# A hybrid mixer and mixture-of-experts block on one core: fewer and differently grouped matmuls, a new order at the router, and quarter-chunk loads for the last expert

## The chip, the core and the metric

The kernel runs on one core of a Trainium2 chip. The metric is the time of one execution on the device, in microseconds (us), as the median of several runs.

## The reference

256 tokens of width 1024 pass through a mixer with two parallel head groups, and then through 32 experts of which each token takes four. All is float32.

```python
h  = x + concat(ssd(n1(x)), mlstm(n1(x))) @ w_out      # 16 SSD heads of 64, 8 mLSTM heads of 128
# SSD:   y[t] = sum_(s<=t) (C[t].B[s]) * exp(sum of a over s+1..t) * dt[s] * x[s]
# mLSTM: scores q[t].k[s] * exp(G[s] - max), causal, divided by a denominator
# both from proj = n1(x) @ w_in, w_in being 1024 x 6688; w_out is 2048 x 1024
logits = n2(h) @ w_router + b_router                   # 32 experts
top_val, top_idx = top_k(logits, 4); gates = softmax(top_val)
# for each expert e, on the tokens that chose it:
hh  = xn @ w_gate_up[e] + b_gate_up[e]                 # 1024 x 2048
act = (clip(hh[:, 1024:], -7, 7) + 1) * g * sigmoid(1.702 * g)   # g = min(hh[:, :1024], 7)
y   += gate * (act @ w_down[e] + b_down[e])            # 1024 x 1024
return rms_norm(h + y)
```

## The kernel before

The mixer multiplies in a split form: each operand is a rounded high part and the rest, and three matmuls make a product (`split_product`); ScalarE (ACT) makes the high part of a weight unit and VectorE (DVE) the rest. By-channel units come first, then twelve by-token units between which the 16 SSD heads and the 8 mLSTM heads are worked off, then the output projection of eight units for two tiles of 128 tokens, then the router. Each expert takes 64 token slots: a one-hot matrix gathers its tokens on TensorE (PE), gate-and-up and down products run as two column tiles of 64 rows side by side, and a scatter adds the result to four PSUM banks. An expert's weights are 12.58 MB in six chunks of 2.1 MB, which one queue loads in a fixed order into nine buffers; a buffer's load waits until the last reader of its old content is done, and the first experts' buffers are those of the mixer. The scatter of one expert, and the gather of the next but one, stand between the gate-and-up and the down products of an expert.

Of the kernel before, what the change touches and what calls it, by code (L numbers as in the profile page):

```python
# [69 lines left out]
CYCLE = 3  # L70
LOOPS = 9
# [23 lines left out]
def hybrid_block(nc, x_d, norm_mix_w, w_in, conv_w, conv_b, dt_bias, a_log, d_skip, ssm_norm_w,  # L95
# [7 lines left out]
    with ctx:  # L103
# [8 lines left out]
        with (nc.sbuf_tensor("ringr", [P, SLOTS, SLOTW], f32r) as ringr,  # L112
              nc.sbuf_tensor("smallr", [P, KT, 32], f32r) as small_lo,
              nc.sbuf_tensor("xl", [P, KT, T], f32r) as xl,
              nc.sbuf_tensor("negG_lo", [H_LSTM, T], f32r) as negG_lo,
              nc.sbuf_tensor("mix_hi", [P, KT, T], f32r) as mix_hi,
              nc.sbuf_tensor("mix_lo", [P, KT, T], f32r) as mix_lo,
              nc.sbuf_tensor("bias", [P, 3, 512], f32r) as bias):
            pass
# [3 lines left out]
        negG = sb("negG", [H_LSTM, T])  # L123
# [6 lines left out]
        negG_hi = sb("negG_hi", [H_LSTM, T], f32r)  # L130
        identr = sb("identr", [H_LSTM, H_LSTM], f32r)
# [13 lines left out]
        nmr = convf[0:1, D:2 * D]  # L145
        xy = sb("xy", [P, 2 * TT * D])
# [27 lines left out]
        negm = sb("negm", [P, P], bf16)  # L174
# [17 lines left out]
        XS, YS, HS, FS = 0, 6, 12, 18  # L192
        junk = csig[:, :, :].rearrange("p a (b d) -> p a b d", b=2)
        ls = sb("ls", [P, 6, TT, H_LSTM])
        dsp = sb("dsp", [P, 7, TT * NS])
        dtt = sb("dtt", [P, TT, H_SSM])
        at = sb("at", [P, TT, H_SSM])
        r0 = sb("r0", [P, H_SSM])
# [5 lines left out]
        XT = convf[:, 0:512]  # L204
# [8 lines left out]
        Pm = decf[:, 0:TT * SL].rearrange("p (t s) -> p t s", t=TT)  # L213
# [20 lines left out]
        hT_banks = [B[2:4], B[4:6]]  # L234
# [9 lines left out]
        s_piece = [sem(f"last_chunk_piece{q}") for q in range(3)]  # L244
        used = sem("chunks_used")
# [12 lines left out]
        s_pj, s_pe, s_pa, s_raw, s_cv, s_cs, s_cd = (sem(n) for n in (  # L258
            "proj_psum", "channels_evicted", "tokens_evicted", "first_tap_ready", "conv_sum", "conv_sigmoid",
            "conv_done"))  # L260

        s_xsp, s_xse, s_cbp, s_cbe, s_seg, s_dec, s_m, s_y, s_yev = (sem(n) for n in (
            "xs_psum", "xs_evicted", "cb_psum", "cb_evicted", "seg_psum", "ssd_decay", "ssd_weights",
            "ssd_y_psum", "ssd_y_evicted"))
# [4 lines left out]
        s_zs, s_yg, s_yr, s_nsq, s_osg, s_lr, s_lm, s_hln, s_mxp, s_mxh, s_mxe, s_woh, s_wol, s_ou, s_ha, s_op, s_h = (sem(n) for n in (  # L269
            "z_sigmoid", "y_gated", "y_rms", "num_squares", "o_sigmoid", "head_variance", "head_rms", "hlstm_ready",  # L270
            "mixed_psum", "mixed_high", "mixed_low", "w_out_high", "w_out_low", "w_out_units_used", "h_ssm_added", "out_proj_psum", "h_ready"))
# [6 lines left out]
        s_P, s_Pg, s_xg, s_XT, s_gu, s_g, s_sig, s_gs, s_act, s_pt, s_ptg, s_atp, s_aT, s_dnb, s_dn, s_os, s_sca0, s_sca = (  # L278
            sem(n) for n in ("P_ready", "Pg_sel_ready", "gathered_psum", "XT_ready", "gate_up_psum", "gate_clipped",
# [23 lines left out]
        def is_item(m, n):  # L303
            return isinstance(m, int) and m == n

# [30 lines left out]

        tile_cols = (slice(0, P), slice(P, 2 * P))
# [14 lines left out]
        def _(sp):  # L352
# [43 lines left out]
            def buffer_released(m, c):  # L396
# [7 lines left out]
                elif is_item(m, SECOND) and c == 1:  # L404
                    sp.wait_ge(s_op, 2)
# [12 lines left out]
            def load_last_chunk():  # L418

                m, c = NE - 1, CPE - 1  # L420
# [24 lines left out]
            for m in range(SECOND + 1 + CYCLE * LOOPS, NE):  # L445
                for c in range(CPE - (m == NE - 1)):
                    load_chunk(m, c)
            load_last_chunk()
# [17 lines left out]
        def _(pool):  # L466
# [14 lines left out]
            diagonal(negm[:, :], ALU.is_ge, -BIG, -1, [[1, P]])  # L481
# [21 lines left out]
            G.memset(gates[:, 5, :], 1.0)  # L503
            G.memset(v1[:, :, :, HD_LSTM:VW], 1.0).then_inc(c_consts, 1)
# [22 lines left out]
        def _(ac):  # L527
# [11 lines left out]
            def w_high(u):  # L539
# [5 lines left out]
                S.activation(w_hi[u % NHB], unit(ring, u), ACT.Copy).then_inc(s_wh, 1)  # L545
# [22 lines left out]
            for i in range(NQK):  # L568
# [26 lines left out]
                if i == NCH + 10:  # L595
                    ac.wait_ge(s_gh, 1)
                    S.activation(gates[:, 6, :], gates[:, 4, :], ACT.Exp, scale=-1.0).then_inc(s_em, 1)
                    S.activation(identr[:, :], ident[0:H_LSTM, 0:H_LSTM], ACT.Copy)
                    S.activation(negG_hi[:, :], negG[:, :], ACT.Copy).then_inc(s_ngh, 1)

            ac.wait_ge(s_gte, 1)

            def by_token_tile(n):

                quarter, bank = n % 4, B[6 + n % 2]
                if n + 2 < N_IN * 2 - NQK // 2:
                    w_high(NQK // 2 + n + 2)
                ac.wait_ge(s_pj, NQK + n + 1)
                if n < 4:
                    for t in range(TT):  # L610
                        ins = S.activation(v1[:, t, 2 * quarter:2 * quarter + 2, 0:HD_LSTM],
                                           bank[:, t * UW:(t + 1) * UW].rearrange("p (h d) -> p h d", h=2), ACT.Copy)
                    ins.then_inc(s_pa, 1)
                else:
                    S.activation((z, og)[n // 4 - 1][:, :, quarter * UW:(quarter + 1) * UW],
                                 bank[:, :].rearrange("p (t n) -> p t n", t=TT), ACT.Copy).then_inc(s_pa, 1)
# [16 lines left out]
            def mixed(r):  # L633
                ac.wait_ge(s_mxp, r + 1)
                for c in (2 * r, 2 * r + 1):
                    ins = S.activation(mix_hi[:, c % KT, :], B[6 + r % 2][:, (c % 2) * T:(c % 2 + 1) * T], ACT.Copy,
# [59 lines left out]
            ac.wait_ge(s_nfw, 16)  # L696
            for t in range(TT):
                ac.wait_ge(s_hTp, 2 * t + 2)
                for j in range(4, KT):
                    S.activation(hT[:, j, t * P:(t + 1) * P], hT_banks[t][1][:, (j - 4) * P:(j - 3) * P], ACT.Copy,  # L700
                                 scale=nfw[:, j:j + 1]).then_inc(s_hTa, 1)
                link(S.activation(decf[:, 0:D], xp[:, t, :], ACT.Square, accum_out=st[:, HS + t:HS + t + 1]))
                rms(st[:, HS + 2 + t:HS + 3 + t], st[:, HS + t:HS + t + 1]).then_inc(s_rm3, 1)
# [6 lines left out]
            def expert(m):  # L710
# [6 lines left out]
                ac.wait_ge(s_dn, m + 1)  # L717
                S.activation(outS, outb[:, :], ACT.Copy).then_inc(s_os, 1)  # L718

            with ac.Fori(0, NE) as n:  # L720
                expert(n)
            ac.wait_ge(s_tab, 1)
# [18 lines left out]
        def _(ve):  # L741
            link = chain(ve, c_dve)

            def transposed(dst, bank, t, wgt, done):

                V.tensor_tensor(dst[:, 0:4, t * P:(t + 1) * P], bank[:, :].rearrange("p (j t) -> p j t", j=4),
                                wgt[:, 0:4].unsqueeze(2).broadcast_to([P, 4, P]), ALU.mult).then_inc(done, 1)
# [18 lines left out]
            def w_low(u):  # L766

                ve.wait_ge(s_wh, u + 2)
                V.tensor_tensor(unit(ringr, u), unit(ring, u), w_hi[u % NHB], ALU.subtract).then_inc(s_wl, 1)  # L769
# [47 lines left out]
            def lstm_gates():  # L817
# [6 lines left out]
                V.tensor_scalar(negG[:, :], gates[:, 3, :], -1.0, None, ALU.mult)  # L824
# [23 lines left out]
            def gates_by_token():  # L848
                ve.wait_ge(s_gtp, 1)
                V.tensor_copy(agT[:, :, :, :].rearrange("p a t h -> p (a t h)"), B[5][:, 80:112])  # L850
                V.tensor_copy(r0[:, :], B[5][:, 64:80]).then_inc(s_gte, 1)
# [19 lines left out]
            for i in range(NCH, NQK):  # L871
# [18 lines left out]
                if i == I_CB:  # L890
                    cb_masked(0)
                    cb_masked(1)
            ve.wait_ge(s_cbe, 2)
            ve.wait_ge(s_xse, 4)
            for h in range(H_SSM):
                ve.wait_ge(s_dec, h + 1)
                V.tensor_tensor(dec[:, h % 3, :], dec[:, h % 3, :], cbm[:, h // 8, :], ALU.mult).then_inc(s_m, 1)
                if h % 2:
                    w_low(NQK // 2 + h // 2 + 2)
                if h % 8 == 7:  # L900
                    half = h // 8
                    ve.wait_ge(s_y, h + 1)
                    for t in range(TT):
# [10 lines left out]
            def mixed_low(r):  # L914

                ve.wait_ge(s_mxh, r + 1)
                for c in (2 * r, 2 * r + 1):
                    ins = V.scalar_tensor_tensor(mix_lo[:, c % KT, :], B[6 + r % 2][:, (c % 2) * T:(c % 2 + 1) * T],
# [9 lines left out]
            for h in range(0, H_LSTM, 2):  # L928
# [4 lines left out]
                if h == H_LSTM - 2:  # L933
                    w_out_low(0)
                    mixed_low(0)
                if h == 6:
# [45 lines left out]
            w_out_low(5)  # L982
            gated(2)
            gated(3)
            mixed_low(5)
# [3 lines left out]
            ve.wait_ge(s_ou, 4)  # L989
            for t in range(TT):  # L990
# [5 lines left out]
                w_out_low(6 + t)  # L996
                mixed_low(6 + t)

            def choose(t):

                ve.wait_ge(s_op, t + 1)
                ve.wait_ge(s_ha, t + 1)
                for half in range(2):
                    cs = slice(2 * half, 2 * half + 2)
                    ins = V.tensor_tensor(xn[t][:, cs, :, :],
                                          B[(4, 0)[t] + half][:, :].rearrange("q (c p i) -> q c p i", c=2, i=2),
                                          x[:, t, half * 512:(half + 1) * 512].rearrange("q (c p i) -> q c p i", c=2, i=2),
                                          ALU.add)
                ins.then_inc(s_h, 1)
                ve.wait_ge(s_hTp, 2 * t + 1)  # L1010
                transposed(hT, hT_banks[t][0], t, nfw, s_hTv)
# [576 lines left out]
```

## Time and profile before

| | before |
|---|---|
| time, median of 3 (lowest to highest) | 1216.46 us (1214.8 to 1223.19) |
| profiled execution: time, span | 1216.37 us, 1214.5 us |
| PE busy | 1169.9 us (96%) |
| DVE busy / ACT busy | 336.1 us (28%) / 265.2 us (22%) |
| DMA | 442.58 MB, mean 364 GB/s over the span |
| one expert on PE, start of gate-and-up to the next | 28.57 us |
| a gather on PE, one expert | 3.52 us |
| spacing of split matmuls, 256 columns / 512 columns | 0.12 us / 0.227 us |
| last gate-and-up chunk, issue to the start of its products | 36.68 us |

Busy is the time in which an engine works; PE is busy nearly all the time in the mixer and in the expert stage. The granted clock of PE is at full speed in all slices of the page. From slice 9 on the DMA engines are busy in nine tenths or more of each slice at 399 to 430 GB/s.

### The profile page before, as it was taken

Reading aid. Unit: us, or ns where it says so; the run is one execution under the profiler, and the core shown is the slowest. Engines: PE = TensorE matmul, PEld = TensorE weight load, DVE = VectorE, ACT = ScalarE, POOL = GpSimd, SP = SyncE. Lnnn points to the kernel's source line nnn. Section 1 sums busy time; section 2 is a strip of 40 time slices with the busy share of each in tenths; the row PEclk is TensorE's granted clock in tenths of the full one; section 3 lists DMA queues with packets and bytes.
Section 4 is the critical chain, followed back from the end, with each engine's and each line's share of the span. In section 5 each row is a group of like instructions: output and inputs, shape, how many; then the busy total and the mean of one; then the engine's idle time right before and its main releaser. Section 6 shows DMA issues by size and latency. Waiting matters only on the chain.

```text
span 1214.5 us, 15735 instructions
## 1 busy us (share of the span) xinstructions
PE 1169.9 (96%) x6591; PEld 634.0 (52%) x6591; DVE 336.1 (28%) x599; ACT 265.2 (22%) x428; POOL 36.5 (3%) x64
## 2 busy tenths in 40 slices
PE   7999999999999999999999999999999999999996
PEld 6899999875444444444444444444444444444442
DVE  5886535664121121111111111112212111111112
ACT  5564455731111111111111111111111111111112
POOL 2330101000000000000000000000000000000000
PEclk9999999999999999999999999999999999999999
DMA  7744333549999999999999999999999999999994
GB/s 233 280 156 142 139 115 120 209 185 399 408 427 427 429 426 430 428 428 430 426 430 429 427 429 430 427 430 428 428 430 427 430 430 427 429 428 428 429 425 200
DMA packets 50236, 442.58 MB, mean 364 GB/s; under 512 B 7693, under 2 KB 9817, under 8 KB 25754
## 3 DMA queue, kind: packets, MB, share of 16 engines
q1 hardware_dynamic: 49738, 440.78, 87.1%
q0 software_dynamic: 464, 1.31, 0.3%
q8 instruction: 26, 0.43, 0.1%
q14 instruction: 8, 0.07, 0.0%
HBM read 441.02 MB, written 1.05 MB: 364 GB/s over the span
## 4 chain that ended last, share of the span: by engine, by line
PE 72%; DMA 3%; ACT 2%; DVE 1%; issue 0%; DVEq 0%; ACTq 0%
PE bank L1443 53%; PE bank L1437 9%; PE bank L1527 5%; DMA ring<-in_w_gate_up_dram 3%; PE bank L1448 2%; ACT conv L716 2%; PE bank L1501 1%; PE bank L1495 1%; PE bank L1162 0%; PE bank L1164 0%; PE bank L1163 0%; PE bank L1372 0%; DVE ringr L926 0%; DVE xy L1131 0%; PE bank L1151 0%
## 5 line engine op out<-in xcount | busy, mean ns | idle before, releaser
L1443 PE MATMUL bank<-ring,conv 128*64 128x512 f32 x2064 | 456.6, 594 | 12.0 <-ACT conv L716 10.6
L1443 PEld LDWEIGHTS bank<-ring,conv 128*64 128x64 f32 x2064 | 144.9, 137 | 294.3 <-issue 282.3
L1074 DVE TENSOR_SCALAR conv<-bank 128x512 f32<-128x512 f32 x32 | 22.1, 692 | 653.5 <-PE bank L1443 653.5
L1162 PE MATMUL bank<-ringr 128*128 128x256 f32 x416 | 120.5, 290 | 4.6 <-POOL ringr L507 2.8
L1437 PE MATMUL bank<-dec,xp 128*128 128x64 f32 x1024 | 117.9, 273 | 0.0
L1437 PEld LDWEIGHTS bank<-dec,xp 128*128 128x128 f32 x1024 | 116.9, 192 | 0.8 <-DVE dec L1057 0.8
L712 ACT ACTIVATE conv<-conv 128x512 f32<-128x512 f32 x32 | 20.2, 630 | 436.8 <-DVE conv L1074 436.8
L1162 PEld LDWEIGHTS bank<-ringr 128*128 128x128 f32 x416 | 80.6, 194 | 5.5 <-POOL ringr L507 3.0
L1443 PE MATMUL bank<-qk,conv 128*64 128x512 f32 x336 | 76.7, 598 | 4.5 <-ACT conv L716 4.5
L1443 PE MATMUL bank<-xy,conv 128*64 128x512 f32 x336 | 75.7, 592 | 0.0
L1443 PE MATMUL bank<-vz,conv 128*64 128x512 f32 x336 | 75.7, 592 | 0.0
L718 ACT ACTIVATE conv<-bank 128x512 f32<-128x512 f32 x32 | 19.1, 597 | 230.6 <-PE bank L1443 230.6
L1527 PE MATMUL bank<-conv,dec 64*128 64x512 f32 x256 | 63.6, 615 | 0.7 <-ACT conv L718 0.7
L1163 PE MATMUL bank<-xl,ringr 128*128 128x256 f32 x224 | 64.1, 286 | 0.0
L1164 PE MATMUL bank<-ringr 128*128 128x256 f32 x224 | 64.1, 286 | 0.0
L769 DVE TENSOR_TENSOR ringr<-ring,ringr 128x2048 fp32r<-128x2048 f32 x23 | 54.4, 2369 | 24.2 <-ACT ringr L545 24.2
L1163 PE MATMUL bank<-ringr 128*128 128x256 f32 x192 | 54.3, 283 | 0.0
L1164 PE MATMUL bank<-ringr,xl 128*128 128x256 f32 x192 | 54.3, 283 | 0.0
L1443 PEld LDWEIGHTS bank<-xy,conv 128*64 128x64 f32 x336 | 24.5, 137 | 47.6 <-issue 47.6
L545 ACT ACTIVATE ringr<-ring 128x2048 fp32r<-128x2048 f32 x25 | 47.7, 1909 | 6.8 <-DMA ring<-in_w_in_dram 6.8
L1443 PEld LDWEIGHTS bank<-vz,conv 128*64 128x64 f32 x336 | 24.1, 137 | 48.0 <-issue 48.0
L1443 PEld LDWEIGHTS bank<-qk,conv 128*64 128x64 f32 x336 | 22.3, 136 | 47.6 <-issue 40.0
(287 smaller groups left out, 1094.0 us busy)
## 6 DMA issues: line engine op xcount, KB each, us to landing
ring<-in_w_gate_up_dram SPq DMA_DIRECT2D x85, 2048.0 KB, 23.0
ring<-in_w_down_dram SPq DMA_DIRECT2D x43, 2048.0 KB, 24.4
xy<-in_w_gate_up_dram SPq DMA_DIRECT2D x21, 2048.0 KB, 24.5
ring<-in_w_in_dram SPq DMA_DIRECT2D x12, 2048.0 KB, 7.9
vz<-in_w_gate_up_dram SPq DMA_DIRECT2D x11, 2048.0 KB, 22.3
qk<-in_w_gate_up_dram SPq DMA_DIRECT2D x11, 2048.0 KB, 20.9
qk<-in_w_down_dram SPq DMA_DIRECT2D x10, 2048.0 KB, 24.0
vz<-in_w_down_dram SPq DMA_DIRECT2D x10, 2048.0 KB, 25.4
```

The source lines that it names most:

```text
L545: S.activation(w_hi[u % NHB], unit(ring, u), ACT.Copy).then_inc(s_wh, 1)
L712: S.activation(sig, gmin, ACT.Sigmoid, scale=ALPHA).then_inc(s_sig, 1)
L716: S.activation(actT, hg[:, :], ACT.Copy).then_inc(s_aT, 1)
L769: V.tensor_tensor(unit(ringr, u), unit(ring, u), w_hi[u % NHB], ALU.subtract).then_inc(s_wl, 1)
L1074: V.tensor_scalar(gmin, hg[:, :], LIMIT, None, ALU.min).then_inc(s_g, 1)
L1162: mm(out, lhs_hi, rhs_hi, start=start, stop=False)
L1163: mm(out, lhs_hi, rhs_lo, start=False, stop=False)
L1164: return mm(out, lhs_lo, rhs_hi, start=False, stop=stop)
L1437: ins = mm(xb[:, j * SL:(j + 1) * SL], xp[:, t, j * P:(j + 1) * P], Pm[:, t, :], start=t == 0, stop=t == TT - 1)
L1443: ins = mm(bank[hf * SL:(hf + 1) * SL, :], lhsT[hf], rhs[hf], start=start, stop=stop)
L1448: return mm(bank[:, :], sel[:, :], bias[:, k, :], start=start, stop=False)
L1527: ins = mm(ybank[t][hf][:, :], PTg[rows, t, :], outS[rows, :], start=False, stop=last, skip_group_check=again)
```

## The change

The decay and product for the part that is carried from the first token tile into the second are no longer made head by head: two matmuls of 512 columns make it for eight heads each, and DVE multiplies and adds it. By-token units cover 512 columns and half of the rows instead of 256 columns and all rows. The mLSTM maxima take three matmuls of 384 columns per head instead of six. The router's weight is multiplied by the norm's weight ahead of time, the h tiles are added, transposed and evicted by halves, positions and the first gather go tile by tile. One gather serves two experts at 128 columns. The output projection's units 4 and 5 do both tiles in turn; the ring slot that waited for the fifth count of used units waits for the sixth, which now comes before units 6 and 7. The last expert's last gate-and-up chunk is loaded in four pieces with a semaphore each, and its output is copied out of PSUM by DVE.

```diff
-                    sp.wait_ge(*((s_ou, 2), (s_ou, 4), (s_ou, 5), (s_op, 2))[g - N_IN])
+                    sp.wait_ge(*((s_ou, 2), (s_ou, 4), (s_ou, 6), (s_op, 3))[g - N_IN])
...
--- before.py
+++ after.py
+            def load_in_pieces(m, c, pieces):
                 buffer_released(m, c)
                 b = expert_buffer(m, c)
+                src = wgu_v[m, c, :, :] if c < 4 else wdn_v[m, c - 4, :, :]
                 for q in range(4):
-                    done = s_piece[q] if q < 3 else full[b]
-                    sp.dma_start(buffers[b][:, q * D:(q + 1) * D],
-                                 wdn_v[m, 1, :, q * D:(q + 1) * D]).then_inc(done, 16)
...
+                    if m == NE - 1 and c in (3, CPE - 1):
+                        load_in_pieces(m, c, s_gpiece if c == 3 else s_piece)
+                    else:
+                        load_chunk(m, c)
...
-                S.activation(dec[:, h % 3, 0:2 * P], B[h % 2][:, 0:2 * P], ACT.Exp)
-                S.activation(dec[:, h % 3, 2 * P:3 * P], B[h % 2][:, 2 * P:3 * P], ACT.Exp,
-                             bias=r0[:, h:h + 1]).then_inc(s_dec, 1)
+                S.activation(dec[:, h % 3, 0:2 * P], B[h % 2][:, 0:2 * P], ACT.Exp).then_inc(s_dec, 1)
...
-                S.activation(outS, outb[:, :], ACT.Copy).then_inc(s_os, 1)
-            with ac.Fori(0, NE) as n:
+                if not is_item(m, NE - 1):
+                    ac.wait_ge(s_dn, m + 1)
+                    S.activation(outS, outb[:, :], ACT.Copy).then_inc(s_os, 1)
...
+            add_h(0, 0)
+            add_h(0, 1)
+            add_h(1, 0)
+            choose(0)
+            add_h(1, 1)
+            position_table(0)
+            for q in range(2):
+                ve.wait_ge(s_hTp, 4 + q)
+                V.tensor_copy(hT[:, 4 + 2 * q:6 + 2 * q, P:2 * P],
+                              hT_banks[1, 1][q][:, 0:2 * P].rearrange("p (j t) -> p j t", j=2)).then_inc(s_hTv, 1)
+            pick_tile((0, 1), 0).then_inc(s_P0, 1)
+            choose(1)
+            position_table(1)
+            pick_tile((0, 1), 1).then_inc(s_P, 1)
...
             swiglu(NE - 1)
+            ve.wait_ge(s_dn, NE)
+            V.tensor_copy(outS, outb[:, :]).then_inc(s_os, 1)
...
             def by_token(n):
-                i, u = NQK + n, NQK // 2 + n
+                u, c, lower_rows = NQK // 2 + n, n // 2, n % 2 == 0
                 unit_split(u)
-                bank_free(i)
                 for t in range(TT):
+                    if lower_rows and c == 0:
+                        pe.wait_ge(s_pe, NQK - 1 + t)
+                    elif lower_rows:
+                        pe.wait_ge(s_pa, 2 * c - 1 + t)
                     rows = slice(t * P, (t + 1) * P)
-                    for j in range(KT):
-                        ins = split_product(B[6 + i % 2][:, t * UW:(t + 1) * UW], xh[:, j, rows], xl[:, j, rows],
-                                            w_hi[u % NHB][:, j, :], unit(ringr, u)[:, j, :], j == 0, j == KT - 1)
+                    for k in range(4):
+                        j = 4 * (n % 2) + k
+                        ins = split_product(B[6 + t][:, :], xh[:, j, rows], xl[:, j, rows], high_unit(u)[:, k, :],
+                                            token_unit(ringr, u)[:, k, :], j == 0, j == KT - 1)
+                    if t == 0 and not lower_rows:
+                        ins.then_inc(s_pt0, 1)
                 ins.then_inc(s_pj, 1)
...
                 mm(bank[:, 0:P], a[:, 0, :], tri_le[:, :], start=True, stop=True)
-                mm(bank[:, P:2 * P], a[:, 1, :], tri_le[:, :], start=True, stop=True)
-                mm(bank[:, 2 * P:3 * P], at[:, 1, h:h + 1].broadcast_to([P, P]), tri_le[:, :],
-                   start=True, stop=True).then_inc(s_seg, 1)
...
-                mm(B[3][:, c:c + HD_SSM], w[:, 2 * P:3 * P], xd0, start=True, stop=False)
-                mm(B[3][:, c:c + HD_SSM], w[:, P:2 * P], xd1, start=False, stop=True).then_inc(s_y, 1)
+                mm(B[3][:, c:c + HD_SSM], w[:, P:2 * P], xd1, start=True, stop=True).then_inc(s_y, 1)
+            def carry(g):
+                mm(B[4 + g][:, :], cbm[:, g, 2 * P:3 * P], xe[:, g * 512:(g + 1) * 512], start=True,
+                   stop=True).then_inc(s_yo, 1)
...
+                if n == 1:
+                    pe.wait_ge(s_xe, 1)
+                    carry(0)
+                    carry(1)
...
-                selh = identr[:, h:h + 1].broadcast_to([H_LSTM, P])
-                mm(gb[:, 0:T], selh, negG_hi[:, :], start=True, stop=False)
-                mm(gb[:, 0:T], selh, negG_lo[:, :], start=False, stop=False)
-                mm(gb[:, 0:P], identb[:, :], negm[:, :], start=False, stop=True)
-                mm(gb[:, T:T + P], selh, negG_hi[:, P:T], start=True, stop=False)
-                mm(gb[:, T:T + P], selh, negG_lo[:, P:T], start=False, stop=False)
-                mm(gb[:, T:T + P], identb[:, :], negm[:, :], start=False, stop=True).then_inc(s_gb, 1)
+                selh = identr[:, h:h + 1].broadcast_to([P, P])
+                mm(gb[:, 0:3 * P], identb[:, :], negm[:, :], start=True, stop=False)
+                mm(gb[:, 0:3 * P], selh, negG_hi[:, :], start=False, stop=False)
+                mm(gb[:, 0:3 * P], selh, negG_lo[:, :], start=False, stop=True).then_inc(s_gb, 1)
...
             mix_transposes(1)
             pe.wait_ge(s_sc, H_LSTM)
-            for u in range(4):
+            for u in range(6):
                 if u in (1, 2):
                     mix_transposes(u + 1)
                 out_products(u, 0)
-                if u == 3:
+                if u >= 3:
                     mix_transposes(u + 1)
+                if u == 4:
+                    pe.wait_ge(s_ha, 1)
                 out_products(u, 1).then_inc(s_ou, 1)
-            for u in range(4, UO):
-                if u < UO - 1:
-                    mix_transposes(u + 1)
-                ins = out_products(u, 0)
-            ins.then_inc(s_op, 1)
-            pe.wait_ge(s_ha, 1)
-            for u in range(4, UO):
-                ins = out_products(u, 1)
-                if u == 5:
-                    ins.then_inc(s_ou, 1)
-                    pe.wait_ge(s_h, 1)
-                    pe.wait_ge(s_ha, 2)
-                    transpose_x(xp, 0, hT_banks[0], s_hTp)
-                if u == 6:
-                    router_logits(0)
-            ins.then_inc(s_op, 1)
...
+            mix_transposes(7)
+            out_products(6, 0)
+            out_products(7, 0).then_inc(s_op, 1)
...
+            pe.wait_ge(s_ha, 2)
+            out_products(6, 1, (0,))
+            out_products(7, 1, (0,)).then_inc(s_op, 1)
+            transpose_h(0, 0)
+            transpose_h(0, 1)
+            out_products(6, 1, (1,))
+            pe.wait_ge(s_wrn, 1)
+            pe.wait_ge(s_hTa, 1)
+            router_logits(0, range(4))
+            pe.wait_ge(s_hTa, 2)
+            router_logits(0, range(4, KT)).then_inc(s_lgp, 1)
+            transpose_h(1, 0)
+            out_products(7, 1, (1,)).then_inc(s_op, 1)
+            pe.wait_ge(s_hTa, 3)
+            router_logits(1, range(4))
+            pe.wait_ge(s_M, 1)
+            mm(posb[:, 64:96], tri_lt[:, :], mall[:, 0, 0:NE], start=True, stop=True).then_inc(s_pos, 1)
+            transpose_h(1, 1)
+            pe.wait_ge(s_hTv, 1)
+            router_logits(1, (4, 5))
+            pe.wait_ge(s_hTv, 2)
+            router_logits(1, (6, 7)).then_inc(s_lgp, 1)
+            pe.wait_ge(s_P0, 1)
+            for g in range(2):
+                gather_tile(g, 0, (xb, outb)[g])
+            pe.wait_ge(s_M, 2)
+            mm(posb[:, 96:128], ones[:, :], mall[:, 0, 0:NE], start=True, stop=False)
+            mm(posb[:, 96:128], tri_lt[:, :], mall[:, 1, 0:NE], start=False, stop=True).then_inc(s_pos, 1)
             residual(1, 0)
...
+            pe.wait_ge(s_P, 1)
+            for g in range(2):
+                gather_tile(g, 1, (xb, outb)[g]).then_inc(s_xg, 1)
...
+            def gather(p, g):
+                pe.wait_ge(s_P, p + 1)
+                for j in range(4):
+                    o = (4 * g + j) * P
                     for t in range(TT):
-                        ins = mm(xb[:, j * SL:(j + 1) * SL], xp[:, t, j * P:(j + 1) * P], Pm[:, t, :], start=t == 0, stop=t == TT - 1)
+                        ins = mm((xb, hu)[g][:, j * P:(j + 1) * P], xp[:, t, o:o + P], Pm[:, t, :],
+                                 start=t == 0, stop=t == TT - 1)
...
+                    pieces = in_pieces and c == 3
+                    if j % 2 == 0 and not pieces:
                         arrived(c)
                     w = weights(c)
-                    lhsT = XT[:, j * SL:(j + 1) * SL]
+                    lhsT = XT[j // 4][:, (j % 4) * P + k * SL:(j % 4) * P + (k + 1) * SL]
                     for bank, o in ((hg, 0), (hu, FF)):
                         o += (j % 2) * 2 * FF
+                        if pieces and o < 3 * FF:
+                            pe.wait_ge(s_gpiece[o // FF], 16)
+                        elif pieces:
+                            arrived(c)
                         ins = column_tiles(bank, [lhsT] * 2, [w[:, o:o + 512], w[:, o + 512:o + 1024]],
...
             def main_item(m):
                 n = number(m)
                 weights, arrived = (lambda c: buffers[expert_buffer(m, c)]), (lambda c: loaded(m, c))
-                gate_up(n, weights, arrived)
+                gate_up(n, pair_of(m), side(m), weights, arrived, in_pieces=is_item(m, NE - 1))
                 if is_item(m, FIRST):
+                    for c in range(4):
+                        residual(0, c)
                     pe.wait_ge(s_tab, 1)
                 else:
+                    if is_item(m, SECOND):
+                        for c in range(1, 4):
+                            residual(1, c)
                     scatter(n - 1)
                 transpose_gates()
-                if not is_item(m, NE - 1):
-                    gather(n + 2)
+                if not isinstance(m, int) or m < NE - 2:
+                    if side(m) == 1:
+                        pe.wait_ge(s_ucl, n + 1)
+                    gather(pair_of(m) + 1, side(m))
                 down(n, weights, arrived, in_pieces=is_item(m, NE - 1))
```

## Rows read from the trace of the kernel before

**Rows 1.** Busy us (and instructions) per engine, PE clock, DMA share, GB/s, by window.
```profile
core 0: us, PE busy (x) PEld busy (x) DVE busy (x) ACT busy (x) POOL busy (x), PEclk, DMA share, GB/s
...
240.00:260.00 20.00, 17.03 (x81) 13.46 (x80) 18.82 (x33) 7.91 (x11) 0.00 (x0) 1.00 0.59 239
...
600.00:900.00 300.00, 295.25 (x1516) 125.28 (x1514) 48.88 (x100) 36.78 (x52) 0.00 (x0) 1.00 1.01 428
```

**Rows 2.** The chain of waits near its end: start us, us, what.
```profile
1151.84 36.68 DMA ring<-in_w_gate_up_dram
1188.56 3.68 PE bank L1443 x16
```

**Rows 3.** Timeline of PE in the mLSTM heads: start us, us, instruction.
```profile
200.01 0.39 PE L1357 MATMUL bank<-vz,dec 128*128 128x129 f32 x2
200.24 0.39 PE L1358 MATMUL bank<-vz,dec 128*128 128x129 f32 x2
...
203.03 0.38 PE L1342 MATMUL bank<-negG_hi,identr 8*128 8x256 f32 x1
...
204.02 0.36 PE L1162 MATMUL bank<-ringr 128*128 128x256 f32 x1
```

More of the change, by code:

```diff
@@ L244, in hybrid_block @@
         s_piece = [sem(f"last_chunk_piece{q}") for q in range(3)]
+        s_gpiece = [sem(f"last_gate_up_piece{q}") for q in range(3)]
         used = sem("chunks_used")
@@ L445, in _ @@
             for m in range(SECOND + 1 + CYCLE * LOOPS, NE):
-                for c in range(CPE - (m == NE - 1)):
-                    load_chunk(m, c)
-            load_last_chunk()
+                for c in range(CPE):
+                    if m == NE - 1 and c in (3, CPE - 1):
+                        load_in_pieces(m, c, s_gpiece if c == 3 else s_piece)
+                    else:
+                        load_chunk(m, c)
             sp.wait_ge(s_tab, 1)
@@ L694, in _, with evict_hT @@
             mixed(UO - 1)
[L696 to L703, printed above, removed]
+            def evict_hT(t, half):
+                ac.wait_ge(s_hTp, 2 * t + half + 1)
+                S.activation(hT[:, 4 * half:4 * half + 4, t * P:(t + 1) * P],
+                             hT_banks[t, half][0][:, :].rearrange("p (j t) -> p j t", j=4), ACT.Copy).then_inc(s_hTa, 1)
+            ac.wait_ge(s_h, 2)
+            link(S.activation(late_junk, xp[:, 0, :], ACT.Square, accum_out=st[:, HS:HS + 1]))
+            rms(st[:, HS + 2:HS + 3], st[:, HS:HS + 1]).then_inc(s_rm3, 1)
+            evict_hT(0, 0)
+            evict_hT(0, 1)
+            ac.wait_ge(s_h, 3)
+            link(S.activation(late_junk[:, 0:512], xp[:, 1, 0:512], ACT.Square, accum_out=st[:, 28:29]))
+            link(S.activation(st[:, 29:30], st[:, 28:29], ACT.Identity, scale=RSQRT_D, bias=epst[:, :]))
+            evict_hT(1, 0)
+            ac.wait_ge(s_h, 4)
+            link(S.activation(late_junk[:, 0:512], xp[:, 1, 512:], ACT.Square, accum_out=st[:, HS + 1:HS + 2]))
+            S.activation(st[:, HS + 3:HS + 4], st[:, HS + 1:HS + 2], ACT.Sqrt, scale=RSQRT_D,
+                         bias=st[:, 29:30]).then_inc(s_rm3, 1)
             for t in range(TT):
@@ L902, in _ @@
                     ve.wait_ge(s_y, h + 1)
+                    ve.wait_ge(s_yoe, 2 * half + 2)
                     for t in range(TT):
@@ L981, in _, with add_ssm @@
             mixed_low(4)
[L982 to L985, printed above, removed]
             ve.wait_ge(s_yr, 1)
             link(V.reciprocal(st[:, YS + 4:YS + 6], st[:, YS + 2:YS + 4]))
-            ve.wait_ge(s_ou, 4)
-            for t in range(TT):
+            def add_ssm(t):
+                ve.wait_ge(s_ou, 4)
                 for half in range(2):
@@ L995, in _, with add_h @@
                 ins.then_inc(s_ha, 1)
-                w_out_low(6 + t)
-                mixed_low(6 + t)
-            def choose(t):
[L1001 to L1011, printed above, removed]
+            gated(2)
+            w_out_low(5)
+            add_ssm(0)
+            mixed_low(5)
+            gated(3)
+            w_out_low(6)
+            mixed_low(6)
+            add_ssm(1)
+            w_out_low(7)
+            mixed_low(7)
+            def add_h(t, half):
+                ve.wait_ge(s_op, 1 if t == 0 else 2 + half)
+                ve.wait_ge(s_ha, t + 1)
+                cs = slice(2 * half, 2 * half + 2)
+                V.tensor_tensor(xn[t][:, cs, :, :],
+                                B[(4, 0)[t] + half][:, :].rearrange("q (c p i) -> q c p i", c=2, i=2),
+                                x[:, t, half * 512:(half + 1) * 512].rearrange("q (c p i) -> q c p i", c=2, i=2),
+                                ALU.add).then_inc(s_h, 1)
+            def choose(t):
                 ve.wait_ge(s_rm3, t + 1)
@@ L1097, in _, with next_gated, main_pair @@
             V.tensor_copy(tab[:, :], tabf[:, :]).then_inc(s_tab, 1)
-            def main_item(n):
-                swiglu(n)
-                ve.wait_ge(s_xg, n + 2)
-                gathered()
-                pick(n + 2)
+            def next_gated(n):
                 ve.wait_ge(s_dnb, n + 1)
                 pick_gated(n + 1)
-            with ve.Fori(0, NE - 1) as n:
-                main_item(n)
+            def main_pair(a, more):
+                swiglu(a * 2)
+                next_gated(a * 2)
+                swiglu(a * 2 + 1)
+                for g in range(2):
+                    ve.wait_ge(s_xg, a * 2 + 3 + g)
+                    gathered(g)
+                if more:
+                    pick((a * 2 + 4, a * 2 + 5))
+                next_gated(a * 2 + 1)
+            with ve.Fori(0, NE // 2 - 2) as a:
+                main_pair(a, True)
+            main_pair(NE // 2 - 2, False)
+            swiglu(NE - 2)
+            next_gated(NE - 2)
             swiglu(NE - 1)
+            ve.wait_ge(s_dn, NE)
+            V.tensor_copy(outS, outb[:, :]).then_inc(s_os, 1)
             ve.wait_ge(s_tab, 1)
@@ L1114, in _ @@
                     ve.wait_ge(s_sca, i + NE)
-                    ve.wait_ge(s_P, i + NE + 1)
+                    ve.wait_ge(s_P, i + NE // 2)
                     ve.wait_ge(s_Pg, i + NE)
-                    pick(v)
+                    pick((v, v))
                     pick_gated(v)
-                    ve.wait_ge(s_xg, i + NE + 1)
-                    gathered()
+                    for g in range(2):
+                        ve.wait_ge(s_xg, i * 2 + NE + 1 + g)
+                        gathered(g)
                     swiglu(i + NE)
@@ L1148, in transpose_x @@
                 for j in range(KT):
-                    if src is scr and j % 4 == 0:
+                    if j % 4 == 0:
                         pe.wait_ge(s_xs, 2 * t + j // 4 + 1)
@@ L1367, in _, with out_products @@
                 lstm_product(2 * n + 1)
-            def router_logits(t):
-                pe.wait_ge(s_hTv, t + 1)
-                pe.wait_ge(s_hTa, 4 * t + 4)
-                for j in range(KT):
-                    ins = mm(B[6 + t][:, 0:NE], hT[:, j, t * P:(t + 1) * P], wr[:, j, :],
-                             start=j == 0, stop=j == KT - 1)
-                ins.then_inc(s_lgp, 1)
-            def out_products(u, t):
+            def out_products(u, t, parts=(0, 1)):
                 if t == 0:
@@ L1384, in out_products @@
                     tokens = slice(t * P, (t + 1) * P)
-                    for half in range(2):
+                    for half in parts:
                         bank = B[2 * t + half] if c < 8 else B[(4, 0)[t] + half]
@@ L1429, in _, with transpose_h @@
-            mm(xb[:, 96:128], ones[:, :], mall[:, 0, 0:NE], start=True, stop=False)
-            mm(xb[:, 96:128], tri_lt[:, :], mall[:, 1, 0:NE], start=False, stop=True).then_inc(s_pos, 1)
-            residual(1, 1)
-            def gather(p):
-                pe.wait_ge(s_P, p)
-                for j in range(KT):
+            mix_transposes(7)
+            out_products(6, 0)
+            out_products(7, 0).then_inc(s_op, 1)
+            def transpose_h(t, half):
+                pe.wait_ge(s_h, 2 * t + half + 1)
+                banks = hT_banks[t, half]
+                for k in range(4):
+                    o = (4 * half + k) * P
+                    bank, col = banks[k * len(banks) // 4], k % (4 // len(banks)) * P
+                    ins = E.transpose(bank[:, col:col + P], xp[:, t, o:o + P], ident[:, :])
+                    if len(banks) == 2 and k % 2 or k == 3:
+                        ins.then_inc(s_hTp, 1)
@@ new lines, in router_logits, with residual, gather_tile @@
+            def router_logits(t, js):
+                for j in js:
+                    ins = mm(logit_banks[t][:, 0:NE], hT[:, j, t * P:(t + 1) * P], wr[:, j, :],
+                             start=j == 0, stop=j == KT - 1)
+                return ins
+            def residual(t, c):
+                mm(ybank[t][c // 2][:, c % 2 * T:(c % 2 + 1) * T], ident[:, :], xn[t][:, c, :, :],
+                   start=c % 2 == 0, stop=False)
+            def gather_tile(g, t, bank):
+                for j in range(4):
+                    o = (4 * g + j) * P
+                    ins = mm(bank[:, j * P:(j + 1) * P], xp[:, t, o:o + P], Pm[:, t, :], start=t + j == 0,
+                             stop=t == TT - 1 and j == 3)
+                return ins
@@ new lines, in _ @@
+            pe.wait_ge(s_hTa, 3)
[8 more added lines that the diff above has]
+            pe.wait_ge(s_P0, 1)
+            for g in range(2):
+                gather_tile(g, 0, (xb, outb)[g])
@@ L1558, in _ @@
                     weights, arrived = (lambda c: buffers[c]), (lambda c: pe.wait_ge(full[c], over_fills(i, c)))
-                    gather(i + NE + 2)
-                    gate_up(i + NE, weights, arrived)
+                    for g in range(2):
+                        gather(i + NE // 2, g)
+                    gate_up(i + NE, i + NE // 2, 0, weights, arrived)
                     transpose_gates()
```

214 lines of the change are left out of this document (127 added, 87 removed).

## The prediction

> In the expert stage both TensorE and the DMA engines are nearly full, but DMA is the limit: between 600 and 900 us it is saturated at 428 GB/s [rows 1]. An expert's 12.58 MB then take 29.4 us, while TensorE takes 28.57 us per expert. TensorE eats up the lead of the loads and reaches their front at the end: the last gate-and-up chunk lands 36.7 us after its issue, and only then does the final chain start [rows 2]. Pairing the gathers takes about 1.8 us per expert from TensorE (half of 3.52), and I credit it with nothing.
>
> What counts is how early the saturated stream starts, which the mixer on TensorE sets, and the tail behind the last landing.
>
> Mixer: a float32 product costs 0.23 us of TensorE [rows 3]. The 16 SSD heads lose one each in decay and in product: 32 x 0.22 = 7 us, less 1.8 us for two 512-column float32 products that come in. Per LSTM head six matmuls in 0.99 us [rows 3] become three of about 0.17 us: 8 x 0.5 = 4 us. Twelve token units go from 48 x 0.12 us to 24 x 0.227 us: 3.7 us. Together 12.9 us. The output projection gives perhaps 1 us of its waits for DVE back; DVE is busy 18.82 of 20 us there [rows 1], so no more. The earlier release of two chunks and the shorter router path fill some 4 us of idle DMA around 268 and 293 us.
>
> Tail: in pieces, only about 0.9 of the 3.68 us [rows 2] stays behind the last landing, 2.7 us less. With DVE evicting, ACT's table load leaves the path: 0.5 us.
>
> Sum: 12.9 + 1 + 4 + 3.2 = 21 us, so 1195 us; I say 1196.
>
> The strongest way to a slower kernel is that TensorE, now waiting for a chunk again and again, is granted less clock: at a mean of 0.85 its 26.8 us per expert become 31.5, 2.1 over the DMA's 29.4 and for some 20 experts 42 us more, about 1237 us. If instead DVE holds the output projection at its old time, about 1208 us remain.
>
> Predicted 1196 us, range 1186 to 1207; faster by over 1% 0.84, within 1% 0.13, slower 0.03.

## The result, and the profile after

The changed kernel takes 1199.6 us, median of 4 runs (1197.76 to 1200.57), against 1216.99 us for the kernel before in the same runs (1214.8 to 1223.19). The ratio is 0.9847, with a 95% interval of 0.9809 to 0.9885. The profiled execution took 1199.04 us, with a span of 1197.3 us: 17.2 us less than the span before. The whole interval lies more than 1% under 1.

The head of the page of the changed kernel:

```profile
span 1197.3 us, 13874 instructions
...
PE 1112.7 (93%) x5717; PEld 554.3 (46%) x5717; DVE 336.9 (28%) x607; ACT 258.8 (22%) x405; POOL 36.8 (3%) x66
...
DMA packets 50671, 442.62 MB, mean 370 GB/s; under 512 B 7741, under 2 KB 9865, under 8 KB 26314
```

PE is busy 57 us less, but the kernel is only 17 us shorter. The windows of the changed kernel (columns as in [rows 1]) show where the rest went:

```profile
227.00:247.00 20.00, 19.33 (x92) 15.74 (x91) 16.12 (x31) 7.47 (x9) 0.00 (x0) 1.00 0.67 251
...
600.00:900.00 300.00, 274.42 (x1320) 103.59 (x1318) 48.55 (x100) 36.78 (x52) 0.00 (x0) 1.00 1.01 429
```

Between 600 and 900 us PE (TensorE) now has 26 us of idle time where it had 5, and the DMA engines move 429 GB/s where they moved 428 before. The lighter gathers have become waits for weights. The waits of PE over the whole span of the changed kernel (us in total, times, longest us):

```profile
PE bank L1583 <- DMA ring<-in_w_gate_up_dram: 27.9, 26, 1.9
...
PE bank L1583 <- DMA xy<-in_w_gate_up_dram: 8.2, 7, 1.2
PE bank L1583 <- DMA vz<-in_w_gate_up_dram: 6.3, 7, 1.3
```

That is 42 us. Before, the same view had one wait for expert weights:

```profile
PE bank L1443 <- DMA ring<-in_w_gate_up_dram: 0.5, 1, 0.5
```

The chain of the changed kernel (start us, us, what) has an expert every 26.83 us at first; at 585 us PE reaches the front of the loads and stays there (the chain then jumps from a product back to the issue of the load that it waited for):

```profile
324.43 10.52 PE bank L1583 x48
...
351.26 10.52 PE bank L1583 x48
...
549.99 35.07 DMA xy<-in_w_gate_up_dram
585.10 3.65 PE bank L1583 x16
...
1130.56 37.86 DMA vz<-in_w_gate_up_dram
1168.47 7.11 PE bank L1583 x32
```

A rate that stays at 428 to 429 GB/s when PE has time to spare is a limit of the transfers. The Trainium skill, "Perfetto Trace Analysis", section "Roofline", says that a single core on trn2 is bounded by its 16 DMA engines at about 435 GB/s in all; the 428 GB/s at a busy share of 1.01 agree.

So the 17.2 us must be in the start of this stream of weights and in the tail behind it. The issues of the loads (start us, us, queue, what) in the changed kernel:

```profile
209.92 0.34 SPq L461 DMA_DIRECT2D vz<-in_w_gate_up_dram  x1
...
247.02 0.80 SPq L461 DMA_DIRECT2D ring<-in_w_gate_up_dram  x2
261.97 0.80 SPq L461 DMA_DIRECT2D ring<-in_w_down_dram  x2
...
278.02 0.33 SPq L461 DMA_DIRECT2D ring<-in_w_gate_up_dram  x1
```

and in the kernel before:

```profile
222.50 0.34 SPq L433 DMA_DIRECT2D vz<-in_w_gate_up_dram  x1
...
268.21 0.80 SPq L433 DMA_DIRECT2D ring<-in_w_gate_up_dram  x2
276.39 0.81 SPq L433 DMA_DIRECT2D ring<-in_w_down_dram  x2
...
294.74 0.33 SPq L433 DMA_DIRECT2D ring<-in_w_gate_up_dram  x1
```

The first of these events is the last mLSTM product, the third the end of the output projection, the fourth the first expert's first chunk used up. They come 12.6, 14.4 and 16.7 us earlier. The second is the pair of chunks with the earlier release; it comes 21.2 us earlier. What the DMA engines had moved by 340 us shows the lead of the stream (windows of the kernel before, then of the changed kernel):

```profile
0.00:340.00 340.00, 320.23 (x2233) 272.90 (x2233) 186.64 (x292) 154.94 (x265) 36.49 (x64) 1.00 0.59 221
...
0.00:340.00 340.00, 322.29 (x1911) 254.34 (x1913) 190.90 (x311) 152.78 (x246) 36.76 (x66) 0.98 0.64 240
```

That is 75.1 and 81.6 MB: 6.5 MB more, or 15.1 us at 428 GB/s. From 280 us on the DMA engines are busy all the time (share 0.99 and 1.00), at 399 GB/s up to 300 us, at 412 up to 340 and at 428 behind that.

### The profile page after: what moved, and what is told of

Its sections match the earlier page's. It is cut to its first block, busy times and chain, and to the rows that moved or that the text cites. A ratio compares the mean times of both kernels' runs of the same rounds, so it can differ in the third digit from the quotient of the medians.

```text
span 1197.3 us, 13874 instructions
## 1 busy us (share of the span) xinstructions
PE 1112.7 (93%) x5717; PEld 554.3 (46%) x5717; DVE 336.9 (28%) x607; ACT 258.8 (22%) x405; POOL 36.8 (3%) x66
## 4 chain that ended last, share of the span: by engine, by line
PE 53%; DMA 36%; DVE 4%; ACT 4%; issue 2%; SPq 1%; DVEq 0%; ACTq 0%
PE bank L1583 31%; DMA ring<-in_w_gate_up_dram 20%; DMA xy<-in_w_gate_up_dram 13%; PE bank L1260 4%; PE bank L1262 4%; PE bank L1261 4%; DMA vz<-in_w_gate_up_dram 3%; PE bank L1673 3%; PE bank L1576 3%; ACT conv L758 1%; PE bank L1647 1%; DVE conv L878 1%; ACT ringr L577 1%; PE bank L1641 1%; PE bank L1588 1%
## 5 line engine op out<-in xcount | busy, mean ns | idle before, releaser
L1583 PE MATMUL bank<-ring,conv 128*64 128x512 f32 x1376 | 308.4, 598 | 12.7 <-ACT conv L758 10.6
L1583 PEld LDWEIGHTS bank<-ring,conv 128*64 128x64 f32 x1376 | 96.2, 137 | 198.6 <-issue 187.2
L1583 PE MATMUL bank<-ring,au 128*64 128x512 f32 x688 | 155.8, 596 | 27.9 <-DMA ring<-in_w_gate_up_dram 27.9
L1583 PEld LDWEIGHTS bank<-ring,au 128*64 128x64 f32 x688 | 46.9, 137 | 133.1 <-issue 81.9
L1260 PE MATMUL bank<-ringr 128*128 128x256 f32 (+1 forms) x320 | 103.9, 325 | 3.2 <-DVE ringr L809 1.8
L1262 PE MATMUL bank<-ringr 128*128 128x256 f32 x224 | 64.5, 288 | 0.0
L1576 PE MATMUL bank<-dec,xp 128*128 128x128 f32 x480 | 58.5, 275 | 0.0
L1576 PEld LDWEIGHTS bank<-dec,xp 128*128 128x128 f32 x480 | 56.0, 192 | 0.0
L1583 PE MATMUL bank<-vz,au 128*64 128x512 f32 x176 | 40.0, 596 | 6.3 <-DMA vz<-in_w_gate_up_dram 6.3
L1261 PEld LDWEIGHTS bank<-xl,ringr 128*128 128x128 f32 x224 | 44.3, 198 | 0.0
```

The source lines that it names most:

```text
L1260: mm(out, lhs_hi, rhs_hi, start=start, stop=False)
L1261: mm(out, lhs_hi, rhs_lo, start=False, stop=False)
L1262: return mm(out, lhs_lo, rhs_hi, start=False, stop=stop)
L1576: ins = mm((xb, hu)[g][:, j * P:(j + 1) * P], xp[:, t, o:o + P], Pm[:, t, :], start=t == 0, stop=t == TT - 1)
L1583: ins = mm(bank[hf * SL:(hf + 1) * SL, :], lhsT[hf], rhs[hf], start=start, stop=stop)
```

## Experiments

All six are edits of the changed kernel. They were measured in two later sets of runs, in which the kernel before took 1218.2 us (for the two gather runs after the first, 1219.7 us) instead of 1217.0. Differences to the 1199.6 us of the change are therefore good to some 1 us, and in the second set to some 3 us.

**Mixer work put back** (`mixer_work_back`). In each SSD head:

```diff
-                mm(bank[:, P:2 * P], a[:, 1, :], tri_le[:, :], start=True, stop=True).then_inc(s_seg, 1)
+                mm(bank[:, P:2 * P], a[:, 1, :], tri_le[:, :], start=True, stop=True)
+                mm(bank[:, 2 * P:3 * P], at[:, 1, h:h + 1].broadcast_to([P, P]), tri_le[:, :],
+                   start=True, stop=True).then_inc(s_seg, 1)
...
+                mm(B[3][:, c:c + HD_SSM], w[:, 0:P], xd0, start=True, stop=True)
                 mm(B[3][:, c:c + HD_SSM], w[:, P:2 * P], xd1, start=True, stop=True).then_inc(s_y, 1)
```

> The changed kernel with the TensorE work of the removed products put back in each of the 16 SSD heads: one 128-column float32 product into unused PSUM columns and one 64-column float32 product that the next one overwrites, 32 in all; nothing else changes. Theory (the end is set by when the saturated stream of expert weights starts, and the mixer on TensorE sets that): 32 x 0.22 us = 7.0 us more, so about 1206.6 us, with every later event of the trace later by 7 us and the waits of TensorE for weights in the expert stage unchanged. Rival (the gain comes from TensorE's lighter load per expert through the paired gathers): the expert stage absorbs it, TensorE being less idle there, and the time stays within 1 us of 1199.6 us.

Measured: 1205.89 us (1204.24 to 1207.04, 4 runs), ratio to before 0.9892 (0.9861 to 0.9923); 6.3 us more than the change, or 5.5 us by the ratios. The loads of this kernel:

```profile
216.03 0.34 SPq L461 DMA_DIRECT2D vz<-in_w_gate_up_dram  x1
...
283.65 0.33 SPq L461 DMA_DIRECT2D ring<-in_w_gate_up_dram  x1
```

Its heads began at 108.88 us and the first of these loads came 107.1 us later; with the change alone it was 109.64 and 100.3 us. That is 6.9 us, as expected. By 340 us the DMA engines had moved 79.2 MB (233 GB/s), 2.4 MB less than with the change, or 5.6 us at 428 GB/s. PE's waits for weights were 44 us where they had been 42: the expert stage absorbed next to nothing although PE idles there. The rival falls.

**The gathers made twice** (`gathers_twice`).

```diff
-                    for t in range(TT):
+                    for t in (0, 1, 0, 1):
                         ins = mm((xb, hu)[g][:, j * P:(j + 1) * P], xp[:, t, o:o + P], Pm[:, t, :],
                                  start=t == 0, stop=t == TT - 1)
```

> The changed kernel with every gather after the first pair's made twice on TensorE (the second overwrites the first with the same values), 1.8 us more per expert, which brings an expert on TensorE back to about 28.6 us as before the change. Theory (the stream of weights at 428 GB/s takes 29.4 us per expert and bounds the stage): no change, 1199.6 us within 1 us, and TensorE's waits for weights fall from 42 us to a few. Rival (paired gathers on TensorE are the main gain): 30 x 1.8 = 54 us more if TensorE bounds the stage throughout, about 1253 us, or at least 10 us more if it bounds half of it.

Measured: 1208.62 us (1206.26 to 1213.29, 6 runs), ratio 0.9924 (0.9893 to 0.9956), 9.0 us more than the change. Neither side had this: not 0, and not 54; the rival's weaker form, at least 10 us if TensorE bounds half of the stage, misses by 1 us. PE never waited for weights in this run, so here PE and not the stream set the end, and its waits have a new line:

```profile
PE bank L1583 <- issue: 8.0, 4, 2.2
```

One of the four (2.0 us, ahead of the first expert) is in the changed kernel too. The other three are one per pass of the loop over six experts, in the same place (timeline of PE, [idle before]):

```profile
506.26 1.94 PE L1583 MATMUL bank<-ring,conv 128*64 128x512 f32 x8 [1.88 <-issue]
...
680.55 1.94 PE L1583 MATMUL bank<-ring,conv 128*64 128x512 f32 x8 [2.22 <-issue]
...
854.48 1.94 PE L1583 MATMUL bank<-ring,conv 128*64 128x512 f32 x8 [1.91 <-issue]
```

The DMA queue that loads instructions moved this between 340 and 1140 us (packets, MB, share), in the changed kernel:

```profile
q8 instruction: 10, 0.16, 0.1%
```

and with the gathers made twice:

```profile
q8 instruction: 38, 0.62, 0.3%
```

The changed kernel loads no instructions between 500 and 1000 us: the loop's code stays in the chip. With the gathers made twice, 8 or 9 packets come in every pass of 174 us. The next two runs separate this from PE's time.

**Long gathers with few instructions** (`long_gathers_few_instructions`).

```diff
                 pe.wait_ge(s_P, p + 1)
+                for _ in range(2):
+                    mm((xb, hu)[g][:, :], ident[:, :], xp[:, 0, 0:512], start=True, stop=True)
                 for j in range(4):
```

> The changed kernel with two 512-column float32 matmuls ahead of every gather in the loop, whose results the gather overwrites: about the same 1.7 us more of TensorE per expert as with the gathers made twice, but with 2 matmuls more per expert instead of 8. Explanation A of the 9 us that the doubled gathers cost (code: the loop's body no longer stays in the instruction buffer, the instruction queue moved 38 loads of 16 KB between 340 and 1140 us instead of 10, and TensorE stood 1.9 to 2.2 us after each jump back to the loop's head): no such stalls here, instruction loads as in the changed kernel, and the end within 2 us of 1199.6 us, as the DMA stream and TensorE then finish about together. Explanation B (TensorE's time per expert itself: at 28.6 us it bounds the stage whatever the code): 1208 us, as with the doubled gathers.

Measured: 1200.08 us (1199.56 to 1200.8, 4 runs), ratio 0.9833 (0.981 to 0.9857). PE in this kernel takes 28.54 us per expert, as before the change:

```profile
1094.28 1.72 PE bank L1574 x4
1096.00 1.78 PE bank L1578 x16
1098.91 10.52 PE bank L1585 x48
...
1122.83 1.72 PE bank L1574 x4
1124.55 1.78 PE bank L1578 x16
1127.45 7.11 PE bank L1585 x32
```

(chain of waits; L1574 are the two added matmuls, L1578 the gather). The instruction queue moved 11 packets, and there were no stalls. The time is that of the change within 0.5 us (by the ratios 1.7 us less), although PE has its old load per expert. So PE's time per expert alone does not cost the 9 us (explanation B); the loop's code does (A). It is a near thing, as PE reached the front of the loads only at the last gate-and-up products, in its one wait for weights:

```profile
1169.54 3.65 PE L1585 MATMUL bank<-vz,au 128*64 128x512 f32 x16 [1.08 <-DMA vz<-in_w_gate_up_dram]
```

With some 1 us more of PE's time in the whole stage, PE and not the stream would have set the end. Of the 9 us with the gathers made twice, the three stalls are 6.0 us. Between the stalls that kernel took 28.68 us per expert ((678.33 - 506.26) / 6) where this one takes 28.57 on average, some 3 us more over 28 experts.

**The gathers made twice, the loop written out** (`gathers_twice_straight`).

```diff
-            with pe.Fori(0, LOOPS) as i:
-                for r in range(CYCLE):
-                    main_item((i, r))
-            for m in range(SECOND + 1 + CYCLE * LOOPS, NE):
+            for m in range(SECOND + 1, NE):
                 main_item(m)
```

> The kernel with the gathers made twice, but TensorE's loop over experts written out, so there are no jumps back. Explanation A in the form that the stall belongs to the jump: the three stalls of about 2 us are gone although the instruction queue loads all the way, and the time falls from 1208.6 to about 1202 us. Explanation B: 1208 us again.

Measured: 1204.02 us (1202.45 to 1204.65, 4 runs), ratio 0.9861 (0.9837 to 0.9885). The three stalls are gone, with 32 instruction packets between 340 and 1140 us. So the stall belongs to the jump back. The time is 2 us more than expected and 4 us more than with few instructions, in the same set of runs. Here the last gate-and-up products wait for weights again:

```profile
1173.98 3.65 PE L1583 MATMUL bank<-vz,au 128*64 128x512 f32 x16 [1.28 <-DMA vz<-in_w_gate_up_dram]
```

against 1169.54 us with few instructions. The stream itself ends later: 88 GB/s from 1185 to 1190 us, where the other kernel moved nothing any more. The 21 packets more are 0.34 MB, by an estimate 0.8 us at 428 GB/s. Why it is 4 us stays open; whether the packets load some of the 16 engines more than others was not tested.

**Two chunks released late** (`late_release`).

```diff
-                    sp.wait_ge(*((s_ou, 2), (s_ou, 4), (s_ou, 6), (s_op, 3))[g - N_IN])
+                    sp.wait_ge(*((s_ou, 2), (s_ou, 4), (s_op, 3), (s_op, 3))[g - N_IN])
```

> The changed kernel, but the loads of the first expert's third and fourth gate-and-up chunks wait for the end of the output projection instead of the sixth count of used units. Both are then issued about 15 us later, at 262 us. Theory (saturated stream): five chunks instead of three are queued at 262 us, 5 x 4.9 = 24.5 us of transfers, so the stream is behind by 24.5 less the 16 us until the next issue, 8.5 us, less what small gaps in the first experts take up: 1206 to 1208 us. Rival (TensorE's own path into the first expert sets the end, and the loads are ahead of it anyway): no change, 1199.6 us within 1 us.

Measured: 1205.63 us (1204.43 to 1206.14, 4 runs), ratio 0.9891 (0.9862 to 0.9921): 6.0 us more (5.4 by the ratios), a little under the forecast. The two loads went out 15.7 us later than with the change (247.02 us):

```profile
262.68 0.81 SPq L461 DMA_DIRECT2D ring<-in_w_gate_up_dram  x2
```

PE's path to the first expert did not get longer (the next load was issued at 277.05 us, 278.02 with the change alone). By 340 us the DMA engines had moved 78.9 MB (232 GB/s), 2.7 MB or 6.4 us less than with the change, and this was still missing at the end, 900 us later. That it is not the forecast 8.5 us fits the rates: with more loads in the queue the stream ran at 426 and 429 GB/s from 280 to 300 and from 300 to 340 us, where the change had 399 and 412, which takes back some 3 us.

**The last gate-and-up chunk whole** (`whole_chunk`).

```diff
-                    if m == NE - 1 and c in (3, CPE - 1):
+                    if m == NE - 1 and c == CPE - 1:
...
-                    pieces = in_pieces and c == 3
+                    pieces = False
```

> The changed kernel with the last gate-and-up chunk loaded whole, with one semaphore. By the prediction the pieces leave 0.9 of 3.68 us behind the last landing, so the time should rise by 2.7 us. By the trace of the changed kernel TensorE is still busy with the chunk before when the pieces land: that chunk's products start at 1168.47 us and both chunks' run without a break to 1175.6, while the last piece should land about 1173.3 us; so without pieces the last 3.65 us would start at 1173.3 and end at 1177, 1.4 us more. Seen in the trace as a wait of about 1.3 us before the last chunk's products.

Measured: 1201.37 us in one run, 1199.04 for the profiled run of the change; with one run the time shows little, and the reading goes by the trace. The timeline of this kernel shows two waits instead of one:

```profile
1169.33 3.65 PE L1583 MATMUL bank<-vz,au 128*64 128x512 f32 x16 [1.24 <-DMA vz<-in_w_gate_up_dram]
1174.22 3.65 PE L1583 MATMUL bank<-ring,au 128*64 128x512 f32 x16 [1.24 <-DMA ring<-in_w_gate_up_dram]
1177.80 1.99 PE L1673 MATMUL bank<-conv,dec 64*128 64x512 f32 x8
```

and that of the change:

```profile
1168.47 3.65 PE L1583 MATMUL bank<-vz,au 128*64 128x512 f32 x16 [1.28 <-DMA vz<-in_w_gate_up_dram]
1171.95 3.60 PE L1583 MATMUL bank<-ring,au 128*64 128x512 f32 x16
1175.48 1.99 PE L1673 MATMUL bank<-conv,dec 64*128 64x512 f32 x8
```

From the start of the third chunk's products to the scatter it takes 8.47 us whole and 7.01 us in pieces: the pieces are worth 1.5 us, not 2.7.

## Why the prediction held in its sum, and which of its terms did not

The forecast was 1196 us, 21 us less than before; measured were 1199.6 us, 17.4 us less.

The main cause of the gain is that the loads of the expert weights, 403 MB at 428 GB/s, run 15 us ahead of where they were: by 340 us the DMA engines had moved 81.6 MB instead of 75.1. The forecast said so, and three runs show it. 32 small products put back into the mixer, 6.9 us of TensorE's time some 1000 us ahead of the end, made the kernel 6.3 us slower (1205.9 us). Two loads released 15 us later made it 6.0 us slower (1205.6 us). And with TensorE's time per expert put back to its old 28.6 us by two wide matmuls ahead of each gather, it still took 1200.1 us: the whole gain is there without the lighter gathers. How it divides between the shorter mixer and the earlier release of two buffers is not shown: the release was 8.2 us ahead of the end of the output projection and is 15.0 us ahead now, and no run has the old distance.

Term by term, from the traces of before and after (profiled spans, 17.2 us):

| term | forecast | shown |
|---|---|---|
| SSD heads and their token units | 7.7 us | 7.4 us (67.3 to 59.9) |
| mLSTM heads and theirs | 5.2 us | 4.0 us (44.3 to 40.3) |
| output projection | 1 us | 1.9 us (53.9 to 52.1) |
| from the end of the projection to the first chunk used | with the early release, 4 us | 2.3 us (18.35 to 16.05) |
| the unchanged start, up to the SSD heads | none | 1.2 us (110.86 to 109.64) |
| given back in the first experts and by the stream | none | -1.5 us |
| pieces of the last gate-and-up chunk | 2.7 us | 1.5 us |
| eviction by DVE (VectorE) | 0.5 us | 0.5 us |

The sum of the first five is 16.7 us, the earlier start of the steady loads; the last gate-and-up chunk came 15.2 us earlier (products from 1188.56 us before; after, the chunk before it at 1168.47 us and 4.89 us for one more, as the run with the whole chunk spaces them). Whether the 1.2 us of the start belong to the change is open: the heads of the seven kernels with the change began between 108.76 and 110.24 us, a spread as large as this term, and the one profile of the kernel before has 110.86. So a part of the agreement in the sum may be luck: the terms that the forecast had, which add up to 21 us there, come to 16 us in the traces with what was given back.

What failed:

- *The tail: with the last gate-and-up chunk loaded in four pieces, only 0.9 of its 3.68 us of products should stay behind the last landing, a gain of 2.7 us.* The forecast looked at the last chunk alone. Chunks land 4.9 us apart, and the products of one take 3.65 us. When the last piece lands, TensorE has begun with this chunk only 1.4 us before, since the chunk ahead of it landed 4.9 us earlier and held TensorE 3.5 us. From the landing of that chunk to the end of the last one's products it took 7.01 us with the pieces and 8.47 us with the chunk loaded whole: 1.5 us.
- *The mLSTM heads and their token units should give 5.2 us; they gave 4.0.* The products for the maxima did fall from 0.99 to about 0.5 us per head (0.51 from 189.56 us to the next product at 190.07), but TensorE now waits 1.6 us for a tile of decay-weighted scores from DVE ahead of one pair of heads. TensorE got shorter and met the next engine.
- *4 us of idle DMA time should be filled by the early release and the shorter router path.* The path from the end of the output projection to the first chunk used gave 2.3 us. Ahead of the first expert TensorE stood 2.03 us (0.90 before), and the first chunk's products then took 5.35 us where they had taken 3.65, at half the clock for a time (granted clock 0.50 from 274 to 276 us; in the kernel before it was 1.00). That half clock is in five of the seven profiles with the change, so it is not a fixed part of it. 1.5 us more were lost between the first chunk and the last: up to 340 us the loads ran at 399 and 412 GB/s and not yet at 428.
- *The pairing of the gathers (one gather for two experts, 1.8 us per expert less on TensorE) was credited with nothing.* For TensorE's time this is shown, with about 1 us to spare: with the old time per expert TensorE still waited 1.1 us for the last chunks. It is not the whole of it: with every gather made twice, 8 more matmuls per expert, the kernel took 1208.6 us, for the greater part because the loop over six experts then no longer stayed in the chip (38 loads of instructions instead of 10), and TensorE stood about 2 us after each of three jumps back. The loop needs six experts only because of the pairing: nine buffers and six chunks repeat after three experts, with pairs after six. Six experts with gathers of the old count would have been as large as the loop that did not stay.

The forecast's way to a slower kernel, less clock from many short waits, did not come: with 42 us of waits for weights the granted clock is 1.00 from 300 to 1160 us. Nor did DVE hold the output projection at its old time: it ended 14.4 us earlier.

## What to carry to other kernels

When a long stage is bounded by transfers, a microsecond saved ahead of it is worth a microsecond at the end, and one saved on another engine within it is worth nothing; so look for the release that lets each of the stage's first loads start. Before crediting a load in pieces, count the products of the chunk before as well: here the pieces gained about the difference between the spacing of landings and the products of one chunk (4.9 less 3.5 us), not three quarters of a chunk. And a longer loop body can cost more than the work in it: look at the instruction queue's packets within the loop.

## What the runs showed of the hardware

- The loop over experts on TensorE: with about 258 matmul and weight-load records per expert, 1,548 in six (774 and 774 from 324.43 to 485.43 us), the instruction queue moved 10 packets of 16 KB in 800 us and none between 500 and 1000 us; with 290 per expert, 1,741 in six, it moved 38, with a stall of 1.88 to 2.22 us once per pass. Written out, the same instructions needed 32 packets and had no stall. The Trainium skill, "Runtime: NRT & Kernel Launch", section "Instruction fetch mechanics", says that TensorE's instruction memory holds 2,048 instructions, refilled in blocks of 16 KiB, and that a taken branch waits for a fetch when its target is not in the current window of two such pages. The packets of 16 KB and the stall behind the jump agree. The two pages do not: the loop with 1,548 records is longer than two blocks of 256 instructions, and it jumped back without a packet and without a stall; here the measurement decides. Waits and register instructions, which the records don't count, come on top of the records. With two wide matmuls ahead of each gather, 1,596 records in six experts, the loop stayed too (11 packets); where between that and 1,741 the limit lies is not shown.
- In five of the eight profiles (the change, its mixer work put back, two wide matmuls ahead of each gather, the gathers made twice with the loop written out, the last chunk whole) TensorE was granted half its clock (1.2 of 2.4 GHz) for some 3 us between 264 and 278 us, in the router's short products and gathers or just behind them; in the other three it was not. In the changed kernel it fell on the first chunk, whose sixteen matmuls took 5.35 instead of 3.65 us. It does not hang on the wait of 2.03 us there, as with the last chunk whole the clock was at 0.50 from 266 to 268 us, and TensorE had been busy 13.28 of the 14 us up to 264 us, with no wait longer than 0.4 us. In the expert stage, with a wait of about 1.25 us ahead of single chunks, the clock never fell.
